# Split bf16 window scores in the mixing stage, and pass-by-pass key and value loads in the attention stage

### Which function is being tuned?

```python
def swa_branch(q, k, v, sinks):            # A_HEADS = 6, A_KV = 2, A_DH = 64, WINDOW = 128
    ...
    scores = jnp.einsum('bnqkgd,bnskd->bnkgqs', qb, kk).astype(jnp.float32) * (A_DH ** -0.5)
    ...
    scores = jnp.where(valid[None, :, None, None], scores + alibi[None, None], -jnp.inf)
    ...
    probs = jax.nn.softmax(jnp.concatenate([scores, sink], axis=-1), axis=-1)[..., :-1]
    out = jnp.einsum('bnkgqs,bnskd->bnqkgd', probs.astype(v.dtype), vv)
    return out.reshape(B, S, A_W)

def stickbreak_branch(q, k, v):            # S_HEADS = 4, S_DH = 64, blocks of 128 queries
    ...
        z = jnp.einsum('bhqd,bhsd->bhqs', qb, kh).astype(jnp.float32) * (S_DH ** -0.5)
        strict = kpos[None, :] < tpos[:, None]
        log_keep = jnp.where(strict, jax.nn.log_sigmoid(-z), 0.0)
        suffix = lax.cumsum(log_keep, axis=log_keep.ndim - 1, reverse=True) - log_keep
        a = jnp.where(strict, jnp.exp(jax.nn.log_sigmoid(z) + suffix), 0.0)
        return jnp.einsum('bhqs,bhsd->bhqd', a.astype(vh.dtype), vh)

def hybrid_layer(...):
    ...
    y = jnp.concatenate([y_m, y_a, y_s], axis=-1) @ w_out
    return x + gate[:, None] * rmsnorm_2(y, g_post)
```

### Which lines change?

In stage 2 the window's queries and keys are no longer kept in f32. For each key group, `q_st` holds the queries' bf16 high part in that group's 64 partitions and the rest (low part) in the other 64; `k_st` holds the keys' high part in both halves, `k_lo` their low part in both. A score block is then two bf16 matmuls over 128 partitions in place of one f32 matmul over 64. ScalarE writes the high parts (six instructions in place of two), VectorE the low parts (six new ones, behind its running maxima), and only then is bank G0 given on. The wait inside the score block (`head_2_scored`) and its order of heads are gone. In stage 3 keys and values of the first four passes are loaded by pairs of blocks, each with a semaphore of its own, the rest in a fifth piece; the output products start at step 9 in place of 8.

```diff
--- before.py
+++ after.py
@@ -884,8 +884,10 @@
         nb, hh = carve3(MH, MD + 1), carve3(MH, MD)
         ym = carve3(MB, T)
         ym_hl = carve(2 * MB * T, BF16).rearrange("p (s b t) -> p s b t", s=2, b=MB)
-        aq = carve3(AG, T)
-        ak, av = carve3(2, T), carve(AKV * AD)
+        q_st = carve(AKV * AG * T, BF16).rearrange("p (g n) -> p g n", g=AKV)
+        k_st = carve(2 * AKV * T, BF16).rearrange("p (s g t) -> p s g t", s=2, g=AKV)
+        k_lo = carve(2 * AKV * T, BF16).rearrange("p (s g t) -> p s g t", s=2, g=AKV)
+        av = carve(AKV * AD)
         av_hl = carve(2 * 3 * AKV * AD, BF16).rearrange("p (v s n) -> p v s n", v=2, s=3)
         sc = carve3(AH, 2 * T)
         ya = carve(AG * T)
@@ -928,7 +930,7 @@
         banks = [ctx.enter_context(nc.psum_tensor(f"m_bank{b}", [P, 512], F32)) for b in range(8)]
         G0, G1, TR, B3, B4, B5, B6, B7 = banks
 
-        names = ("w_zeroed max_rows_done consts_in pool_pre consts_ready bias_ready scale_ready gate_out "
+        names = ("w_zeroed last_scores_added aqk_high max_rows_done consts_in pool_pre consts_ready bias_ready scale_ready gate_out "
                  "x_stat xn_done xT_done hf_done h_hi_done h_lo_done "
                  "gates_done gates_read gate_abs u_done u_copied mz_done mz_read aqk_done aqk_copied tv_done tv_copied "
                  "cols_done neg_max_done cols_exp az_done az_read qk_done qk_copied ktok_turned ktok_copied sqk_done sqk_copied "
@@ -936,7 +938,7 @@
                  "sv_done sv_copied conv_done conv_link conv_exp cu_done skc_done vw_done num_done h_sq h_done hT_done ym_mid ym_done ym_split "
                  "scores_done h_hdone max_done p_done p_scaled pT_done p_hi p_lo av_hi av_lo av_done ya_done ya_split "
                  "rows_done silu_rec silu_done p_link sqk_split ym_out ya_out sq_out sk_out sv_out sz_out dve_pre act_pre dve_link act_link "
-                 "head_2_scored last_scores_added").split()
+                 ).split()
         sem = phase_semaphores(nc, ctx, "m_")
         s = {n: sem(n) for n in names}
         x_in = [sem(f"x_in{n}") for n in range(2)]
@@ -1198,8 +1200,12 @@
 
                 act.wait_ge(s["aqk_done"], i + 1)
                 wait("scores_done", i)
-                act.activation(aq.rearrange("p j t -> p (j t)"), G0[:, 0:AG * T], ACT.Copy, scale=AD ** -0.5)
-                act.activation(ak[:, par, :], G0[:, AG * T:AG * T + T], ACT.Copy).then_inc(s["aqk_copied"], 1)
+                for g in range(AKV):
+                    ps = slice(g * AD, (g + 1) * AD)
+                    act.activation(q_st[ps, g, :], G0[ps, 0:AG * T], ACT.Copy, scale=AD ** -0.5)
+                    for to in range(AKV):
+                        ins = act.activation(k_st[to * AD:(to + 1) * AD, par, g, :], G0[ps, AG * T:AG * T + T], ACT.Copy)
+                ins.then_inc(s["aqk_high"], 1)
                 if not first:
                     p_high(i - 1)
                 act.wait_ge(s["conv_done"], i + 1)
@@ -1367,6 +1373,13 @@
                 link.done(dve.scalar_tensor_tensor(nM_r, m_r, -1.0, nm3[0:MH], ALU.mult, ALU.subtract))
                 link.done(dve.tensor_copy(nm3[FROW:FROW + MH], nM_r))
                 dve.tensor_tensor(nm3[2 * FROW:2 * FROW + MH], nM_r, nm3[FROW:FROW + MH], ALU.subtract).then_inc(s["max_rows_done"], 1)
+                dve.wait_ge(s["aqk_high"], i + 1)
+                for g in range(AKV):
+                    ps, other = slice(g * AD, (g + 1) * AD), slice((1 - g) * AD, (2 - g) * AD)
+                    dve.scalar_tensor_tensor(q_st[other, g, :], G0[ps, 0:AG * T], AD ** -0.5, q_st[ps, g, :], ALU.mult, ALU.subtract)
+                    for to in (ps, other):
+                        ins = dve.tensor_tensor(k_lo[to, par, g, :], G0[ps, AG * T:AG * T + T], k_st[ps, par, g, :], ALU.subtract)
+                ins.then_inc(s["aqk_copied"], 1)
                 if not first:
                     heads_out(i - 1, 1 - par)
                     p_low(i - 1)
@@ -1522,19 +1535,15 @@
                 ins.then_inc(s["hT_done"], 1)
 
             def window_scores(i, par, first):
-                for head in (0, 1, 2, 4, 5, 3):
-                    if head == 3:
-
-                        pe.wait_ge(s["head_2_scored"], i + 1)
+                for head in range(AH):
+                    g, j = head // AG, head % AG
+                    ps, js = slice(g * AD, (g + 1) * AD), slice(j * T, (j + 1) * T)
                     for half in range(1 if first else 0, 2):
                         slot = par if half else 1 - par
-                        g, j = head // AG, head % AG
-                        ps = slice(g * AD, (g + 1) * AD)
                         at = (head % 2) * 2 * T + half * T
-                        ins = pe.matmul((B3, B5, B6)[head // 2][:, at:at + T], aq[ps, j, :], ak[ps, slot, :],
-                                        start=True, stop=True)
-                    if head == 2:
-                        ins.then_inc(s["head_2_scored"], 1)
+                        bank = (B3, B5, B6)[head // 2][:, at:at + T]
+                        pe.matmul(bank, q_st[:, g, js], k_st[:, slot, g, :], start=True, stop=False)
+                        ins = pe.matmul(bank, q_st[:, g, js], k_lo[:, slot, g, :], start=False, stop=True)
                 ins.then_inc(s["scores_done"], 1)
 
             def tile(i, par, half, first, last):
@@ -1695,11 +1704,13 @@
         NZ = 3
         Z, C, O, M = banks[0:3], banks[3:5], banks[5], banks[6:8]
 
-        names = ("consts_in v_in kv_in kv_near kv_rest pool_pre consts_ready wo_in row_done x_in x_out "
+        names = ("consts_in pool_pre consts_ready wo_in row_done x_in x_out "
                  "z_done z_read abs_done abs_exp ln_done sp_done hi_done lo_done cs_done arg_done a_done av_done "
                  "ys_done ys_hi_done ys_lo_done y_done y_read part_read y_sq y_stat_mid y_stat y_scaled y_used y_last").split()
         sem = phase_semaphores(nc, ctx, "s_")
         s = {n: sem(n) for n in names}
+        k_in = [sem(f"k_in{n}") for n in range(5)]
+        v_in = [sem(f"v_in{n}") for n in range(5)]
         q_in = [sem(f"q_in{side}") for side in range(2)]
         yz_in = [sem(f"yz_in{side}") for side in range(SIDES)]
         block = ctx.enter_context(nc.Block())
@@ -1728,7 +1739,7 @@
 
         blocks = [(n, k, b) for n in range(LAST) for k in range(UNITS) for b in range(NY)]
         blocks += [(LAST, k, b) for k in range(UNITS) for b in range(EARLY)]
-        START = 8
+        START = 9
         y_at = {}
         at = 0
         for step in range(START, STEPS):
@@ -1753,9 +1764,13 @@
             wait = waiter(sp)
             k_blocks, v_blocks = (d.rearrange("(n p) f -> p n f", p=P) for d in (sk_d, sv_d))
 
-            def load_kv(name, a, b):
-                sp.dma_start(k_c[:, a:b], k_blocks[:, a:b]).then_inc(s[name], 16)
-                sp.dma_start(v_c[:, a:b], v_blocks[:, a:b]).then_inc(s[name], 16)
+            def load_k(n):
+                a, b = 2 * n, 2 * n + 2 if n < 4 else NT
+                sp.dma_start(k_c[:, a:b], k_blocks[:, a:b]).then_inc(k_in[n], 16)
+
+            def load_v(n):
+                a, b = 2 * n, 2 * n + 2 if n < 4 else NT
+                sp.dma_start(v_c[:, a:b], v_blocks[:, a:b]).then_inc(v_in[n], 16)
 
             def load_q(n):
                 side = n % 2
@@ -1793,16 +1808,22 @@
                         sp.wait_ge(s["y_last"], 2 * (tt + 1))
                     sp.dma_start(out[rows, :], xr[n % 2][:, tt, :]).then_inc(s["x_out"], 16)
 
-            sp.dma_start(k_c[:, 0:2], k_blocks[:, 0:2]).then_inc(s["kv_in"], 16)
+            load_k(0)
             load_q(0)
-            sp.dma_start(v_c[:, 0:2], v_blocks[:, 0:2]).then_inc(s["v_in"], 16)
+            load_k(1)
             load_q(1)
-            load_kv("kv_near", 2, 6)
+            for n in range(2):
+                load_v(n)
+            load_k(2)
+            load_v(2)
             load_yz(0)
+            load_k(3)
             for dst, src in ((wo_hi, w2_hi), (wo_lo, w2_lo)):
                 sp.dma_start(dst[:], src[:, NIN:NIN + D].rearrange("(k p) n -> p k n", p=P)).then_inc(s["wo_in"], 16)
+            load_v(3)
             load_yz(1)
-            load_kv("kv_rest", 6, NT)
+            load_k(4)
+            load_v(4)
             for dst, src in ((g_row[:], gate_d), (gp_row[:], g_post[0])):
                 sp.dma_start(dst, src.partition_broadcast(P)).then_inc(s["consts_in"], 16)
             load_x(0)
@@ -2055,16 +2076,13 @@
         def _(pe):
             wait = waiter(pe)
             pe.wait_ge(s["consts_ready"], 1)
-            pe.wait_ge(s["kv_in"], 16)
 
             def scores(g):
                 n, u, k, diagonal, pair = unit(g)
                 if u == 0:
                     pe.wait_ge(q_in[n % 2], 64 * (n // 2 + 1))
-                    if n == 1:
-                        pe.wait_ge(s["kv_near"], 32)
-                    if n == 3:
-                        pe.wait_ge(s["kv_rest"], 32)
+                    if n < 5:
```

(5 more changed lines are left out.)

### What did one profiled run look like?

One profiled execution on the slowest core, in us unless ns is written; L12 is line 12 of the kernel. 1 busy time (PEld: TensorE's weight loads), 2 busy tenths in 40 slices (PEclk: granted clock), 3 DMA queues, 4 the chain that ended last, 5 costly groups with the idle time before them and its releaser, 6 DMA issues. The chain is left out here.

```text
span 2269.9 us, 48162 instructions
## 1 busy us (share of the span) xinstructions
PE 2087.1 (92%) x19816; PEld 1463.3 (64%) x19816; DVE 1441.9 (64%) x2480; ACT 1142.4 (50%) x2440; POOL 606.9 (27%) x583
## 2 busy tenths in 40 slices
PE   1699999999999999499999999999995799999997
PEld 1466666666666666298999988999985344444442
DVE  6655555555555454256666676667673688888886
ACT  2434444444343443144444444444444688878885
POOL 0420001000000000243333343333442244344442
PEclk9999999999999999699999999999998899999999
DMA  9423222222323220801011001011103721111100
GB/s 397 159 72 96 87 82 86 82 82 77 97 83 94 91 83 33 268 20 31 27 30 46 28 27 31 27 33 43 28 18 97 242 66 43 61 65 39 38 38 28
DMA packets 129994, 174.52 MB, mean 77 GB/s; under 512 B 46960, under 2 KB 98288, under 8 KB 127728
## 3 DMA queue, kind: packets, MB, share of 16 engines
q1 hardware_dynamic: 129488, 170.41, 23.2%
q10 hardware_dynamic: 288, 1.05, 0.1%
HBM read 122.39 MB, written 49.03 MB: 76 GB/s over the span
## 5 line engine op out<-in xcount | busy, mean ns | idle before, releaser
L285 POOL TENSOR_TENSOR g_stage<-g_stage,g_nh_row 128x1024 f32<-128x1024 f32 x16 | 52.4, 3272 | 739.3 <-DVE g_stage L621 739.3
L1862 POOL TENSOR_TENSOR s_hi<-s_sp,s_cols 128x512 bf16<-128x512 f32 x144 | 163.0, 1132 | 301.4 <-DVE s_sp L1973 300.2
L1455 PE MATMUL m_bank<-h_hi,w_all 128*128 128x128 bf16 (+1 forms) x1280 | 219.0, 220 | 20.0 <-POOL m_arena L1057 20.0
L1456 PE MATMUL m_bank<-h_lo,w_all 128*128 128x128 bf16 (+1 forms) x1280 | 218.8, 220 | 0.0
L1457 PE MATMUL m_bank<-h_hi,w_all 128*128 128x128 bf16 (+1 forms) x1280 | 218.8, 220 | 0.0
L1455 PE MATMUL m_bank<-m_h_hi,w_all 128*128 128x128 bf16 (+1 forms) x1280 | 216.7, 219 | 0.0
L1457 PE MATMUL m_bank<-m_h_hi,w_all 128*128 128x128 bf16 (+1 forms) x1280 | 216.5, 219 | 0.0
L1456 PE MATMUL m_bank<-m_h_lo,w_all 128*128 128x128 bf16 (+1 forms) x1280 | 216.5, 219 | 0.0
L684 PE MATMUL g_bank<-w_all,h_hi 128*128 128x512 bf16 x512 | 194.9, 381 | 0.7 <-ACT g_stage L376 0.7
L685 PE MATMUL g_bank<-w_all,h_hi 128*128 128x512 bf16 x512 | 194.8, 380 | 0.0
L686 PE MATMUL g_bank<-w_all,h_lo 128*128 128x512 bf16 x512 | 194.7, 380 | 0.0
(11 more groups left out here) (371 smaller groups left out, 5879.7 us busy)
## 6 DMA issues: line engine op xcount, KB each, us to landing
g_piece<-in_w_dram SPq DMA_DIRECT2D x64, 268.0 KB, 3.3
g_stage<-in_gla_w_in_dram SPq DMA_DIRECT2D x8, 1552.0 KB, 12.4
g_stage<-in_ada_w_dram SPq DMA_DIRECT2D x8, 1536.0 KB, 11.3
g_piece<-in_w_mod_t_dram SPq DMA_DIRECT2D x48, 256.0 KB, 3.2
w_hi<-g_piece_hi SPq DMA_DIRECT2D x64, 134.0 KB, 2.0
w_lo<-g_piece_lo SPq DMA_DIRECT2D x64, 134.0 KB, 2.3
g_xs<-in_x_dram SPq DMA_DIRECT2D x16, 512.0 KB, 4.0
s_xr<-x SPq DMA_DIRECT2D x16, 512.0 KB
```

Source lines behind the costliest of these rows:

```text
L285: pool.tensor_tensor(r_sb.rearrange("p (h e) -> p h e", h=GH), r_sb.rearrange("p (h e) -> p h e", h=GH), nh_row[:].unsqueeze(1).broadcast_ ...
L1455: pe.matmul(out, l_hi, r_hi, start=(k == 0), stop=False)
L1456: pe.matmul(out, l_hi, r_lo, start=False, stop=False)
L1862: pool.tensor_tensor(hi[g % NH][:], sp_[k], one_col.broadcast_to([P, 512]), ALU.mult).then_inc(s["hi_done"], 1)
```

### How long did it take before?

| | us |
|---|---|
| median of three runs (2269.1 to 2272.71) | 2269.36 |
| profiled execution, its own time | 2272.39 |
| its span | 2269.9 |
| PE busy | 2087.1 (92%) |
| DVE busy | 1441.9 (64%) |
| ACT busy | 1142.4 (50%) |
| POOL busy | 606.9 (27%) |

### What happened to the run time?

About level: a run takes 0.42% less time than it did.

The changed kernel takes 2262.45 us (median of six runs, 2261.24 to 2263.15), the kernel before 2270.29 us in runs beside it: ratio 0.9958, 95% interval 0.9948 to 0.9969, so 0.42% faster. The forecast was 2271.5 us, no change; the range (2264 to 2280) missed the time. All times here are medians of runs at the usual clock (mean granted clock 0.972 to 0.982); one further run of the last experiment's kernel, at a clock of 0.936, took 2274.88 us and is left out.

The account below looks back on a forecast made before the run. It took TensorE's unbroken matmuls to bound stage 2 and the third query block's arrival to hold stage 3. Terms +3, +0 and about -1 to +1 summed to 2272 us; it expected 2271.5 us, 8 in 10 between 2264 and 2280.

Parts of the forecast that it names:

- TensorE's pace sets stage 2: Stage 2: TensorE never pauses, each tile one unbroken run of matmuls; only its own pace or a new wait counts.
- The price of the new block: Stage 2 score block: 48 bf16 matmuls cost 2.72 us against 2.53 us; +0.2 us a tile, +3 us over sixteen tiles.
- No new wait before the gate product: Stage 2: VectorE's splits end by 1315.80, TensorE starts the gate product at 1315.73; about half a microsecond of room expected.
- the bound of 2.90: VectorE's six splits, stage 2: four 128-column reads (1.16 us) plus two of 384 columns (at most 0.87 us each).
- five more ScalarE instructions: Stage 2: the new splits add five ScalarE and six VectorE instructions ahead of the gate product.
- a missed release of the bank: Slow-side case, stage 2: the bank is released late, 0.5 us in each tile, giving 2280 us.
- Stage 3 keeps nothing of the 5 us: Stage 3: the 4.98 us bulk-load wait vanishes but returns as a longer wait for the third query block; +0.
- the strongest case against itself: Third query block lands earlier or early steps saved are kept: -5 us in stage 3 against +2, 2264 us.

Follow-up runs that it names:

- the last experiment's kernel: Changed kernel with the copy of u ahead of the exponentials and without the keys' low part in the scores (12 of 24 bf16 matmuls a tile): 2239.93 us, ratio 0.9855.

### Why was the prediction wrong?

The main cause: in stage 2 the window's score block is 12 f32 matmuls a tile, which the change turns into 24 bf16 ones. TensorE, which is busy all the time there, gets a block of 1.43 us for one of 2.53 us; over a whole tile it has about 1.2 us less to do. Two new pauses take about 0.7 us of that back, and the distance from tile to tile falls from 48.32 to 47.86 us. Over 15.5 tiles (the first has half of the scores) that is about 7 us. Up to the first load of stage 3 the changed kernel was 8.53 us ahead of the one before, and a kernel with the same stage 2 and the old stage 3 was 7.36 us ahead; the whole kernel went from 2270.29 to 2262.45 us.

Some names: bank G0 of PSUM takes in turn the product u, the product of the window's queries and keys (here the aq product) and the window's gate product. Each may start only when the one before has been read out. The intra products are TensorE's last f32 matmuls of the mLSTM branch, just ahead of the scores.

- **TensorE's pace sets stage 2: right for the kernel before**, which had no wait of TensorE between 1000 and 1700 us. The changed kernel has two in each tile.
- **The price of the new block, the step that failed.** The forecast read "x24" in the row of the f32 matmuls as 24 matmuls, doubled it to 48 bf16 ones at 0.057 us, and got 2.72 us for 2.53: +3 us over the stage. The pace was right (0.056 us in the new trace), the count was twice too high. An f32 matmul leaves two records; 372 records stood beside 186 matmuls. The code says it plainly: six heads times two halves are twelve. With 24 matmuls the same sum gives 24 x 0.057 = 1.37 us, -1.16 us a tile and -18 us over 15.5 tiles. The new block measured 1.43 us, and with both pauses taken away the tile was 1.20 us shorter than before.
- **No new wait before the gate product: wrong, and by the same step.** The duration was sized well: the six splits of VectorE took 2.33 us (1309.80 to 1312.13), under the bound of 2.90, and on the old clock of the tile they would have ended at 1315.2, half a microsecond before TensorE came. But the room was measured against a TensorE that does not get faster. It now comes earlier, and waits 0.33 us. With the splits moved ahead of four other VectorE instructions that pause vanished and the kernel took 2256.6 us. (The forecast counted five more ScalarE instructions; six replace two, so there are four more. TensorE did not wait for them.) The forecast did name a missed release of the bank, at 0.5 us a tile, but as a loss with nothing gained beside it: 2280 us.
- **A second wait that was not looked for.** VectorE and ScalarE need about 11 us from the end of the intra products to the end of ScalarE's copy of u out of bank G0, and the aq product waits for that copy. The scores and 168 projection matmuls covered this with 0.9 us to spare before (the copy ended at 1302.07, the product began at 1302.95); now they miss it by 0.38 us. The proof is a kernel with half of the new score matmuls left out: TensorE had 0.67 us less to do in a tile, the wait for the copy grew by 0.66 us, and the tile distance stayed at 47.9 us. With the copy moved ahead of the exponentials of the window's weights both pauses vanished and the kernel took 2252.45 us; with half of the scores left out as well, 2239.93 us.
- **The two waits hang together through a third engine.** The copy of u also lets GpSimd's convolution start. When it starts late it runs beside VectorE's chain of small row operations and these are slow (0.97 us for one column that takes 0.15 when GpSimd is idle), and this chain stands before the release of the gate product's bank. From the end of the exponentials to the last split it took 13.5 us, and 11.1 us with the copy moved. The kernel before has the same overlap (a VectorE row of 1.05 us beside GpSimd's at 1309.36), but no wait of TensorE hung on it. That GpSimd is what slows the chain is read from the traces and was not tested by itself.
- **Stage 3 keeps nothing of the 5 us: right in its outcome, in part for another reason.** The forecast had the wait for the bulk load turn into a longer wait for the third query block, which should land when it did before. It did land 48.9 us after the stage's first load (49.1 before), with the DMA engines full (share 1.01 and 1.05). But the wait for it grew only from 10.52 to 12.01 us; most of the rest came back as short waits for VectorE and ScalarE in the first steps, 4.4 us in all. The stage takes 525.6 us for 526.5. With the stage 2 part of the change alone the kernel took 2264.8 us, with a stage 3 of 526.5 us.

The measured time is close to the 2264 us that the forecast gave as the strongest case against itself. That is luck: this case was a gain of 5 us in stage 3 and a loss in stage 2, and the runs show the gain in stage 2.

The new stage 3 took 524.7 to 526.8 us in six kernels that share it, so the 0.9 us between the two first traces is within their scatter. Whether the loads, the semaphores or the later output products make any of it was not separated.

### What carries over to other kernels?

Count matmuls in the code, not in the trace: f32 ones left two records each here, and a count of records taken for a count of matmuls is twice too high. When a change shortens the engine that sets the pace, measure the room of every release against where that engine will then be; room of less than the saving turns into a wait (here 0.9 and 0.5 us of room against a saving of 1.2). And look one engine further: what starts late because a buffer comes free late may run beside the work of a third engine and slow it.

### What did the runs show of the hardware?

- A 128-column f32 matmul over 64 partitions took 0.21 us at a granted clock of 1.00, 3.7 times a 128-column bf16 one over 128 partitions (0.057 us). Two bf16 matmuls over 128 partitions, with high and low parts stacked, give all four partial products in 0.11 us.
- VectorE's small operations beside GpSimd's 128x384 ones took 0.87 and 0.97 us instead of 0.28 and 0.15 us, and the second ended together with GpSimd's. In the kernel before the same one-column operation, which there began just after a 128x384 one of GpSimd had ended, took 0.17 us.
